# A hybrid attention encoder: the sliding stage written as a plain sequence of units

## What was changed

The sliding stage's steps are now written as one loop: unit `n` has the weights of unit `n + 1`, its own transposes, the splits and gates that a table gives for it, one projection chunk, the scores of unit `n + 2` and its own values. Values of a unit are no longer put off to the next one. Two tiles of gates or queries go by chunk in pairs instead of one tile after the other. Three output chunks stand in the last three units; `add (1, 0)` stands behind the last unit's values and the last gate. SyncE follows the same list: the load of tile `j + 2` stands where tile `j` is split, and the reloads stand behind the load that belongs to the split of the second output tile. Counters of rope steps go by their order in the list (`ROPE_AT`).

```diff
-EARLY_OUTS = {(0, 0): ("SAV", 14), (1, 0): ("ST", 17, "main"), (0, 1): ("SAV", 17)}
+EARLY_OUTS = [(0, 0), (1, 0), (0, 1)]
-PACE = 1.25, 1.25
...
-        first, second = proj("sg", 0), proj("sg", 1)
-        tasks += [first[0], second[0], first[1], first[2], second[1], second[2]]
-        for kind, s in (("sq", 2), ("sq", 3), ("sg", 2), ("sg", 3)):
-            tasks += proj(kind, s)
+        in_turn = [(0, 0), (1, 0), (0, 1), (1, 1), (0, 2), (1, 2)]
+        tasks += by_chunk("sg", 0, 1, in_turn)
+        tasks += by_chunk("sq", 2, 3, [(0, 0), (0, 1), (1, 0), (0, 2), (1, 1), (1, 2)])
+        tasks += by_chunk("sg", 2, 3, in_turn)
...
-    def swa_attention(first, last):
-        out = []
-        for n in range(first, last):
+    def swa_attention(fill):
+        extra = {11: high((0, 0), (0, 1)) + low((0, 0)),
+                 12: high((0, 2)) + low((0, 1), (0, 2)),
+                 13: [("gate", 0)] + high((0, 3), (1, 0)),
+                 14: low((0, 3)) + high((1, 1), (1, 2)),
+                 15: low((1, 0), (1, 1)) + high((2, 0), (2, 1)),
+                 16: [("gate", 1)] + high((1, 3), (2, 2)) + low((1, 2), (1, 3)),
+                 17: low((2, 0), (2, 1), (2, 2))}
+        out = fill[0] + [("SZ", 0)] + fill[1] + [("SZ", 1), ("SD", 0)]
+        fill = fill[2:]
+        for n in range(len(UNITS)):
             if n + 1 < len(UNITS):
                 out.append(("SD", n + 1))
+            out += [("ST", n, part) for part in (("main", "meta") if UNITS[n][1] != META_UNIT else ("meta",))]
+            out += extra.get(n, [])
+            for _ in range(2 if n == 0 else 1):
+                out += fill.pop(0)
             if n + 2 < len(UNITS):
                 out.append(("SZ", n + 2))
-            out += [("ST", n, part) for part in (("main", "meta") if UNITS[n][1] != META_UNIT else ("meta",))]
-            out += lagged([], [("SAV", n)])
-        return [(WEIGHT[step[0]], step) for step in out]
+            out.append(("SAV", n))
+            if n == len(UNITS) - 2:
+                out.append(("add", 0, 0))
+        return out + [("gate", 2), ("split", 2, 3), ("add", 1, 0), ("split_low", 2, 3)]
...
-    steps += window[12] + [("SZ", 0)] + lagged([], []) + window[13] + [("SZ", 1), ("SD", 0)]
-    steps += merge(swa_attention(0, HALF), window[14:24], 0.3, PACE[0])
-    late = merge(swa_attention(HALF, len(UNITS)), window[24:], 0.3, PACE[1]) + lagged([], [])
+    flush = lagged([], [])
+    tail = window[12:30]
+    tail[-1] = tail[-1] + flat(window[30:])
+    tail[0] = flush + tail[0]
+    steps += swa_attention(tail + [[("proj", IN_TILES + i, c)] for i, c in EARLY_OUTS])
...
-                for j in range(2, IN_TILES + 2):
-                    load(j)
-                    if ORDER[j - 2][0] in ("sk", "sq"):
-                        for c in range(3):
-                            swap(rope_tile(*ORDER[j - 2][:2]), c)
+                for step in LAYER_STEPS[l]:
+                    if step[0] == "split_w" and step[1] + 2 < TILES:
+                        load(step[1] + 2)
+                        if step[1] == 1:
+                            for i in range(KT):
+                                spill(i)
+                        if step[1] == IN_TILES + 1:
+                            reload()
+                    elif step[0] == "proj" and step[1] < IN_TILES and ORDER[step[1]][0] in ("sk", "sq"):
+                        swap(rope_tile(*ORDER[step[1]][:2]), step[2])
```

More of the change, by code:

```diff
@@ L81 @@
 TILE_OF = {(kind, p): j for j, (kind, p, _) in enumerate(ORDER)}
-WEIGHT = dict(Z=1.0, T=0.6, R=0.0, AV=0.6, AV_rest=0.15, SZ=0.7, SD=0.0, ST=0.4, SAV=1.0, gate=0.0, split=0.0)
+WEIGHT = dict(Z=1.0, T=0.6, R=0.0, AV=0.6, AV_rest=0.15)
 OUT_ORDER = [4, 5, 6, 7, 2, 3, 0, 1]
-EARLY_OUTS = {(0, 0): ("SAV", 14), (1, 0): ("ST", 17, "main"), (0, 1): ("SAV", 17)}
+EARLY_OUTS = [(0, 0), (1, 0), (0, 1)]
 ADDED = [(0, 0), (1, 0)]
-PACE = 1.25, 1.25
 META_UNIT = 8
@@ L174, in swa_fill, with by_chunk @@
         tasks[4] += [("turn_sv", 3), ("turn_sv", 4)]
-        first, second = proj("sg", 0), proj("sg", 1)
-        tasks += [first[0], second[0], first[1], first[2], second[1], second[2]]
-        for kind, s in (("sq", 2), ("sq", 3), ("sg", 2), ("sg", 3)):
-            tasks += proj(kind, s)
+        def by_chunk(kind, a, b, order):
+            pair = proj(kind, a), proj(kind, b)
+            return [pair[i][c] for i, c in order]
+        in_turn = [(0, 0), (1, 0), (0, 1), (1, 1), (0, 2), (1, 2)]
+        tasks += by_chunk("sg", 0, 1, in_turn)
+        tasks += by_chunk("sq", 2, 3, [(0, 0), (0, 1), (1, 0), (0, 2), (1, 1), (1, 2)])
+        tasks += by_chunk("sg", 2, 3, in_turn)
         return delayed(tasks)
@@ L204, in sb_attention @@
         return [(WEIGHT[step[0]], step) for step in out]
-    def swa_attention(first, last):
-        out = []
-        for n in range(first, last):
+    def swa_attention(fill):
+        high = lambda *parts: [("split",) + part for part in parts]
+        low = lambda *parts: [("split_low",) + part for part in parts]
+        extra = {11: high((0, 0), (0, 1)) + low((0, 0)),
[8 more added lines that the diff above has]
+        for n in range(len(UNITS)):
             if n + 1 < len(UNITS):
                 out.append(("SD", n + 1))
+            out += [("ST", n, part) for part in (("main", "meta") if UNITS[n][1] != META_UNIT else ("meta",))]
+            out += extra.get(n, [])
+            for _ in range(2 if n == 0 else 1):
+                out += fill.pop(0)
             if n + 2 < len(UNITS):
                 out.append(("SZ", n + 2))
-            out += [("ST", n, part) for part in (("main", "meta") if UNITS[n][1] != META_UNIT else ("meta",))]
-            out += lagged([], [("SAV", n)])
-        return [(WEIGHT[step[0]], step) for step in out]
+            out.append(("SAV", n))
+            if n == len(UNITS) - 2:
+                out.append(("add", 0, 0))
+        for rest in fill:
+            out += rest
+        return out + [("gate", 2), ("split", 2, 3), ("add", 1, 0), ("split_low", 2, 3)]
     def merge(weighted, fill, lead, pace=1.0):
@@ L306, in ring_uses @@
     proj_read, turn_read, pt_filled = [], [], []
-    copies, v_parts = 0, 0
+    copies, v_parts, raws = 0, 0, 0
     h_at, sum_at, g_at = {}, {}, {}
@@ L318, in ring_uses @@
                 tile, p, _ = ORDER[step[1]]
-                e = p + PAIRS if tile == "sg" else p
                 if tile in ("sk", "sq"):
-                    name, e = "raw_in", rope_tile(tile, p)
-                else:
[L323 to L328, removed]
+                    raws += 1
+                    proj_read.append(("raw_in", raws))
+                elif tile in ("g", "sg"):
+                    g_at[tile, p, step[2]] = len(g_at) + 1
+                    proj_read.append(("g_in", len(g_at)))
+                else:
+                    proj_read.append((tile + "_in", 3 * p + step[2] + 1))
         elif kind == "sum":
@@ L359, in ring_uses @@
             nav += 1
+    rope_at = {}
+    for step in STEPS:
+        if step[0] == "rope_add":
+            rope_at[step[1:]] = len(rope_at) + 1
     totals = dict(proj=np_, z=nz, turn=nt, pt=copies, av=nav)
-    return proj, z, turn, pt, av, pt_left, proj_read, turn_read, pt_filled, h_at, sum_at, g_at, totals
-(PROJ_AT, Z_AT, TURN_AT, PT_AT, AV_AT, PT_LEFT, PROJ_READ, TURN_READ, PT_FILLED, H_AT, SUM_AT, G_AT,
+    return proj, z, turn, pt, av, pt_left, proj_read, turn_read, pt_filled, h_at, sum_at, g_at, rope_at, totals
+(PROJ_AT, Z_AT, TURN_AT, PT_AT, AV_AT, PT_LEFT, PROJ_READ, TURN_READ, PT_FILLED, H_AT, SUM_AT, G_AT, ROPE_AT,
  PER_LAYER) = ring_uses()
@@ L697, in spill @@
                     sp.dma_start(h_spill[:, t, :], X[:, t, :]).then_inc(spilled.sem, 16)
-                if l:
-                    for j in range(2):
-                        load(j)
-                for i in range(KT):
-                    spill(i)
                 def swap(e, c):
-                    sp.wait_ge(raw_in.sem, raw_in.at(l, 3 * e + c + 1))
+                    sp.wait_ge(raw_in.sem, raw_in.at(l, ROPE_AT[e, c]))
                     if e == 0:
@@ L712, in swap, with reload @@
                             .then_inc(raw_swapped[c].sem, 16)
-                for j in range(2, IN_TILES + 2):
-                    load(j)
-                    if ORDER[j - 2][0] in ("sk", "sq"):
-                        for c in range(3):
-                            swap(rope_tile(*ORDER[j - 2][:2]), c)
[L719 to L731, removed]
+                def reload():
+                    sp.wait_ge(spilled.sem, spilled.at(l, 16 * KT))
+                    for i, t in enumerate(OUT_ORDER):
+                        if i == 0:
+                            sp.wait_ge(z_full.sem, z_full.at(l, n["z"]))
+                        elif i == 4:
+                            sp.wait_ge(gated.sem, gated.at(l, 3))
+                        elif i == 6:
+                            sp.wait_ge(turned.sem, turned.at(l, n["turn"]))
```

(18 more changed lines are left out.)

## What the kernel has to compute

```python
def hybrid_layer(h, pos, norm_g, w_in, w_out, sinks):
    u = rmsnorm(h, norm_g)
    sb_q, sb_k, sb_v, sb_g, sw_q, sw_k, sw_v, sw_g = split(u @ w_in)   # 3328 columns
    sb_o = stick_breaking_attention(sb_q, sb_k, sb_v) * silu(sb_g)
    sw_o = sliding_window_gqa(rope(sw_q), rope(sw_k), sw_v, sinks) * silu(sw_g)
    return h + concat([sb_o, sw_o]) @ w_out

# sliding_window_gqa: every chunk of 64 queries sees the 16 meta keys and
# the 128 keys of its own and the previous chunk; softmax with a learned sink
# reference: two layers, then rmsnorm, meta tokens dropped
```

## The kernel as it stood

| | before |
|---|---|
| median of three runs | 1291.12 us |
| the profiled execution's own time | 1289.34 us |
| its span, first to last instruction | 1287.5 us |
| granted TensorE clock, mean | 0.964 of full |
| PE busy | 1218.2 us (95%) |
| DVE busy | 693.3 us (54%) |
| ACT busy | 437.4 us (34%) |
| one high split of a weight (DVE, L1376) | 687 ns |
| one low split of a weight (DVE, L1380) | 1226 ns |
| one add of an output chunk (DVE, L1399) | 517 ns |

### Profiler output for the unedited kernel

How to read it: one execution, slowest core, us unless ns; L and a number is a source line. 1 busy time by engine, 2 the same in 40 slices (tenths; PEclk the granted TensorE clock), 3 DMA queues, 4 the chain that set the end, 5 groups by cost and what they waited for, 6 DMA issues and landing times.

```text
span 1287.5 us, 22496 instructions
## 1 busy us (share of the span) xinstructions
PE 1218.2 (95%) x8910; PEld 1106.8 (86%) x8910; DVE 693.3 (54%) x1373; ACT 437.4 (34%) x1189; POOL 2.5 (0%) x5
## 2 busy tenths in 40 slices
PE   6899999999999989899979999999999999889998
PEld 6798888988888878789979888888888888768998
DVE  6635455464566464743494554555545746573433
ACT  6223333233343333511141333333334333352112
POOL 0000000000000000000000000000000000000000
PEclk8899999999999897899999999999999999799899
DMA  4611010110013021142321110110101221104303
GB/s 168 225 47 34 18 34 18 34 34 18 18 48 70 18 51 33 45 133 56 133 67 50 34 34 19 33 34 18 34 17 41 51 43 41 44 1 140 76 17 132
DMA packets 101687, 69.31 MB, mean 54 GB/s; under 512 B 37824, under 2 KB 95168, under 8 KB 101584
## 3 DMA queue, kind: packets, MB, share of 16 engines
q1 hardware_dynamic: 100720, 66.55, 17.5%
q10 hardware_dynamic: 864, 1.32, 0.3%
HBM read 49.82 MB, written 12.71 MB: 49 GB/s over the span
## 4 chain that ended last, share of the span: by engine, by line
PE 86%; DVE 6%; ACT 3%; issue 3%; DMA 2%; SPq 1%; ACTq 0%; DVEq 0%
PE psum L805 39%; PE psum L809 19%; PE psum L851 7%; PE psum L880 6%; PE psum L863 6%; PE psum L912 2%; PE psum L942 1%; PE psum L949 1%; DVE mix L1321 1%; PE psum L977 1%; PE psum L924 1%; DMA w_raw<-in_w_out 1%; PE psum L893 1%; DVE WL L1380 1%; ACT P_late L1206 1%
## 5 line engine op out<-in xcount | busy, mean ns | idle before, releaser
L805 PE MATMUL psum<-UH,WH 128*128 128x384 f32 (+2 forms) x1632 | 548.4, 336 | 14.0 <-DVE WH L1376 8.0
L809 PE MATMUL psum<-UH,WL 128*128 128x384 f32 (+2 forms) x1632 | 531.6, 326 | 1.5 <-DVE WL L1380 1.5
L805 PE MATMUL psum<-UL,WH 128*128 128x384 f32 (+2 forms) x1632 | 532.3, 326 | 0.0
L805 PEld LDWEIGHTS psum<-UH,WH 128*128 128x128 f32 x1632 | 314.1, 192 | 28.1 <-DVE WH L1376 9.0
L809 PEld LDWEIGHTS psum<-UH,WL 128*128 128x128 f32 x1632 | 314.2, 193 | 2.8 <-DVE WL L1380 2.7
L805 PEld LDWEIGHTS psum<-UL,WH 128*128 128x128 f32 x1632 | 314.4, 193 | 0.3
L1192 ACT ACTIVATE PT<-psum 128x512 f32<-128x512 f32 (+5 forms) x260 | 116.7, 492 | 34.3 <-PE psum L863 18.3
L1183 ACT ACTIVATE X<-psum 128x264 f32<-128x264 f32 (+9 forms) x240 | 91.1, 431 | 77.3 <-PE psum L851 76.8
L1460 DVE TENSOR_TENSOR_SCAN X<-X,stick 16x16 f32<-16x16 f32 (+5 forms) x144 | 100.4, 737 | 23.2 <-ACT X L1183 22.8
L863 PE MATMUL psum<-ident,X 128*128 128x128 f32 x576 | 91.2, 283 | 3.7 <-ACT Vn L1146 2.7
L1463 DVE TENSOR_TENSOR_SCAN X<-X 128x352 f32<-128x352 f32 (+4 forms) x96 | 86.3, 939 | 7.6 <-ACT X L1183 7.6
(11 more groups left out here) (171 smaller groups left out, 1034.7 us busy)
## 6 DMA issues: line engine op xcount, KB each, us to landing
w_raw<-in_w_in SPq DMA_DIRECT2D x36, 512.0 KB, 3.8
h_spill<-X SPq DMA_DIRECT2D x16, 520.0 KB, 6.3
X<-h_spill SPq DMA_DIRECT2D x16, 520.0 KB, 5.9
w_raw<-in_w_in SPq DMA_DIRECT2D x32, 256.0 KB, 3.7
w_raw<-in_w_out SPq DMA_DIRECT2D x16, 256.0 KB, 3.2
w_raw<-in_w_out SPq DMA_DIRECT2D x32, 128.0 KB, 3.4
vT<-dvT SPq DMA_DIRECT2D x40, 50.0 KB, 2.0
vT<-dvT SPq DMA_DIRECT2D x40, 48.0 KB, 1.9
```

The costliest lines, as they stand in the source:

```text
L805: pe.matmul(bank[:, 0:width], WH[:, j % 2, k, :], u[:, k, chunk_uses(c)], start=(k == 0 and u is UH), stop=False)
L809: ins = pe.matmul(bank[:, 0:width], WL[:, j % 2, k, :], UH[:, k, chunk_uses(c)], start=False, stop=(k == KT - 1))
```

## Forecast, written ahead of the run

TensorE, busy 95% of the span, was taken as the bound; some 17 us of gains per layer less 4 us for the late add left 13, 26 in two layers: likeliest 1266 us, 1251 to 1284 eight times in ten.

## Timing with the edit

Run time went down by 2.4%.

| | before | after |
|---|---|---|
| median | 1291.05 us (4 runs) | 1259.49 us (4 runs, 1258.3 to 1262.12) |
| ratio, with its 95% interval | | 0.9764 [0.9742, 0.9785] |
| span of the profiled execution | 1287.5 us | 1258.4 us |
| PE busy, 8,910 matmuls in both | 1218.2 us | 1197.5 us |
| span less PE busy | 69.3 us | 60.9 us |

The kernel is 2.4% faster, 31.6 us by the medians. TensorE does the same 8,910 matmuls (counted in the profiled executions) in 20.7 us less and stands idle for 8.4 us less; together that is the 29.1 us between the two spans. VectorE and ScalarE are as busy as before. Up to 410 us the two traces agree within 0.1 us of TensorE's work, so the gain arises in the two sliding stages: 13.7 us by the last residual add of the first layer (651.68 against 637.94 us), 15.4 us after it.

The account below looks back on a forecast made before the run.

Parts of the forecast that it names:

- TensorE bounds the stage: Sliding stage: TensorE is busy 95% of the span, so only its waits and the slow matmuls after them can be gained.
- The wait of 6.1 us: First layer's sliding stage, TensorE waiting for a late unit's exponential: should go, with about 3 us of half-speed work.
- Output weights fetched sooner: Output weight's load issued units ahead, not behind the gate: returns 2.0 us of wait and near 2 us of slow work.
- the late add: Add (1, 0) behind the last unit and gate: fourth output projection waits 2 us, then runs slowly, costing 4 us.
- Half of the wait for the query and its aftermath: Wait of 2.7 us for a query low half before unit 9: half, with its aftermath, some 4 us, may go.
- The way to slower: Peaks behind splits and ropes on VectorE: scores wait 1.3 us in eight units a layer, 37 us lost, 1302 us; slower 0.09.
- The two large waits: First layer's sliding stage: 6.1 us for a late unit's exponential and 2.0 us for an output weight's high half, both returned.

## Afterwards

### Why the prediction held, and which of its steps did not

**The main cause of the gain of 31.6 us is the new order inside a unit: scores behind the projection chunk and values in their own unit.** With the old order alone put back in the changed kernel, chunks still even and splits still spread, it took 1290.2 us, which is all of the gain. In the profiled executions (1283.7 against 1258.4 us) that is 7.5 us more idle, 9.2 us more lost at the lower clock level and 8.6 us more matmul time at the full clock. The parts do not add up, though. With the chunks made uneven at two units it took 1264.4 us, with the splits and gates bunched 1266.3, with both 1277.5, and with those two and the order inside a unit undone 1300.2. So the order is worth 31 us with the other parts in place and 23 us without them, and chunks and splits together 18 us under the new order and 10 under the old. No run put the new order alone into the kernel before.

The prediction was 1266 us, 1251 to 1284, and 1259.5 us was measured. Its steps:

- **TensorE bounds the stage, and what can be won is waits and half-speed matmuls behind them.** Right for 22.9 of the 29.1 us between the profiled spans: TensorE is 8.4 us less idle and loses 14.5 us less at the lower clock level. The remaining 6.2 us, at the full clock, had no term.
- **The wait of 6.1 us goes, and with it 3 us of slow work, because a unit has one chunk and few splits.** The wait went down to 2.5 us rather than to nothing, and the reason given was incomplete. With four chunks spread evenly in the kernel before, and nothing else changed, the time stayed (1290.1 us, ratio 1.0004): the 6.1 us turned into 3.4, 1.4 and 0.7 us. Without a chunk at unit 14 of the changed kernel the wait there was 2.8 us instead of 2.5. The wait of 6.1 us stood again when the order inside a unit was undone together with chunks and splits; with chunks and splits alone undone the longest wait of that layer was 4.8 us.
- **Output weights fetched sooner return 4 us a layer; the late add costs 4 us a layer.** Both are near the truth, but they were priced as if they were separate. With the early fetch alone undone the kernel took 1260.8 us, hardly more than 1259.5. With the add alone put back early it took 1252.9 us, 3.3 us a layer saved. With the add early and the fetch undone it took 1262.9 us: there the fetch is worth 10 us, 5 a layer, uncertain by some 4 in all because the four runs spread over 10 us. The 1.8 us that TensorE waits for the add, and the slow matmuls behind it, had hidden the transfer.
- **Half of the wait for the query and its aftermath, some 4 us a layer, may go.** The size was off. The wait itself fell only from 2.7 to 2.2 us, but the other waits around it went, and with them most of the lower clock: between 490 and 500 us, TensorE busy in both, it was granted 0.61 before and 1.00 after. Between 465 and 500 us of the first layer TensorE stood 4.6 us idle before and 2.2 after, at a mean granted clock of 0.76 and 0.95. As an estimate from these rows (2.3 us, and 0.19 of 35 us) that is about 9 us, not 4.
- **No term for the order of the kinds of matmul.** This is the step that was missing. A unit with a 400-column chunk takes 7.06 us from scores to scores in the changed kernel and 7.42 us with the old order, at the full clock and without a wait.
- **The way to slower, scores that wait in eight units a layer because the peaks stand behind splits and ropes.** It did not come. Four waits of scores for an exponential or a query are left in the first layer's 18 units, 2.5, 2.2, 1.4 and 0.3 us. The mechanism itself is real: behind the 256-column chunk of unit 14, where VectorE makes a weight split of 0.70 and 1.23 us ahead of the peak, the scores do wait 2.5 us.

So the nearness of the total is in part luck: terms that were too large (the 6.1 us taken as gone altogether) stood beside one that was too small and one that was absent. The two large waits less the 2 us for the late add made 6.1 us less waiting a layer, before any part of the query's wait; in the first layer it was 4.7 us less (16.0 to 11.3). Missing from the sum was what the order saves at the full clock, 6.2 us, and the lower clock gave back more than foreseen, 14.5 us. What stays open is how the effect of the order inside a unit divides between the place of the scores and the place of the values; they were only undone together.

### What to carry to other kernels

Undo the parts of a change one at a time and also in pairs: here 5 and 7 us made 18 together, and an item worth about 10 us showed as 1 because another wait stood in front of it. A part that seems to work only with the others may also work without them: chunks and splits gave 18 us under the new order and 10 under the old. When TensorE alternates between small jobs and projections, look at the chain of a unit that has no wait at all: in these traces what the first matmuls of each kind cost depends on the kind ahead of them, and this repeats from unit to unit. A late add or gate that one matmul group waits for is worth moving even in a change that gains overall; the best kernel of this study (1252.9 us) is the changed one with that single step put back.

### What the runs showed of the hardware

- The first matmuls of one kind cost more or less by what ran ahead of them: values 0.63 us behind transposes and 0.47 behind scores, a projection's first pair 0.56 us behind values and 0.37 behind transposes. The transposes cost 0.59 us behind scores or values and 0.44 behind a chunk, as in these two places of the kernel before:

```profile
549.55 0.59 PE psum L924 x4
...
556.15 0.44 PE psum L924 x4
```

  In the new order the values, whose first matmuls use 48 rows of the array, follow scores on 64 rows, and the chunk, on 128 by 128, follows transposes on all 128 rows (the last two fill 48 columns) instead of values on 128 rows and 64 columns. The Trainium skill, "TensorEngine Tiling (Array Packing)", section "Key Properties", says that changing the tiling mode drains TensorE. The trace agrees with that in which steps are longer, 0.16 and 0.19 us a unit; it shows no mode, and that the drain is their cause was not tried by itself.
- The lower clock followed short waits. In the kernel after, a wait of 1.4 us near 441 us was followed by projection pairs of 0.67 us instead of 0.37, at the lower of the two levels (1.2 instead of 2.4 GHz):

```profile
445.39 0.67 PE psum L811 x2
...
446.39 0.67 PE psum L811 x2
...
447.25 0.36 PE psum L811 x2
```

  The Trainium skill, "Perfetto Trace Analysis", section "Matmul Optimizations", asks for matmuls back to back in batches, because the engine scales its power with its use. The trace agrees: 14.5 us of lower-clock loss went with 8.4 us of idle time.
- The sum of idle time alone does not give the clock. The changed kernel stood idle for 60.9 us at a mean granted clock of 0.978. With the add early and the weights fetched late again it was 61.2 us at 0.970, and with the chunks uneven at two units 67.6 us at 0.976. The same kernel also varies: four runs of the one with the add early and the late fetch took 1259.3 to 1269.0 us at 0.981 to 0.970.
